# Four weight chunks of an input projection regrouped into two groups of 1024 columns, with three of eight row pairs in seven block products

### What does this kernel compute?

```python
h = rms_norm(x, norm_mix_pre[l])                 # 256 x 2048
proj = h @ w_in[l]
a_qkv, b_q, b_kv, b_gate, c_q, c_k, c_v, m_gate = jnp.split(proj, IN_OFFSETS, axis=-1)
a = a_qkv.reshape(bsz, seq, 3, N_DIL_GROUPS, A_HEADS, HEAD_DIM)    # q, k, v: 1536 columns each
o_a = dilated_attention(a[:, :, 0], a[:, :, 1], a[:, :, 2], rel_a)
...
```

### What does the change do?

The third key chunk and the three value chunks become `kv_a`: two groups of 1024 columns, 16 units each. In a group, units 0 and 1 are a row pair of the old kind (its two column halves), units 2 and 3 a row pair in seven block products, and so on three times; four old units end the group. Sums of token blocks are formed during the third query chunk. The transposes of that query chunk (group 0) and of the key chunk (group 1) come after unit 1 of a group. The loops over the second and third query and key chunks are written out.

```diff
-ORDER = [("qk_a", 6, CH), ("v_a", 3, CH), ("q_b", 2, CH), ("kv_b", 2, CH), ...
+ORDER = [("qk_a", 5, CH), ("kv_a", 4, CH), ("q_b", 2, CH), ("kv_b", 2, CH), ...
...
+KV_SEVEN = 3
+KV_UNITS = 2 * CH
+KV = [unit for n in range(KV_SEVEN)
+      for unit in ((False, 2 * n, 0), (False, 2 * n, 1), (True, 2 * n + 1, 0), (True, 2 * n + 1, 1))]
+KV += [(False, p, half) for half in range(2) for p in range(2 * KV_SEVEN, CH)]
+KV_OF = {U0["kv_a"] + KV_UNITS * g + 4 * n + 2: KV_SEVEN * g + n for g in range(2) for n in range(KV_SEVEN)}
+KV_MIXED = 4 * KV_SEVEN
...
 # TensorE
+        def kv_seven(g, n):
...
+            own(1, h_hi[:, odd, low], h_lo[:, odd, low], w4_hi[:, 0, :], w4_lo[:, 0, :]).then_inc(sem("unit_used"), 1)
+            pe.wait_ge(sem("lo_ready"), unit + 2)
+            product(kv_sum(g, 0, 0), h_hi[:, even, low], h_lo[:, even, low], w4_hi[:, 2, :], w4_lo[:, 2, :])
+            product(kv_sum(g, 1, 0), *sums(2), w4_hi[:, 3, :], w4_lo[:, 3, :]).then_inc(sem("unit_used"), 1)
+            pe.wait_ge(sem("kv_t_lo_ready"), 2 * number + 1)
+            own(5, *sums(3), kv_t_hi[:, 1, :], kv_t_lo[:, 1, :])
+            own(7, *sums(0), kv_t_hi[:, 0, :], kv_t_lo[:, 0, :]).then_inc(sem("kv_t_used"), 1)
+            pe.wait_ge(sem("kv_t_lo_ready"), 2 * number + 2)
+            own(6, *sums(1), kv_t_hi[:, 2, :], kv_t_lo[:, 2, :])
+            product(kv_sum(g, 0, 1), h_hi[:, even, high], h_lo[:, even, high], kv_t_hi[:, 3, :], kv_t_lo[:, 3, :]
+                    ).then_inc(sem("kv_t_used"), 1)
+
+        for g in range(2):
+            for j, (seven_products, p, half) in enumerate(KV):
+                if not seven_products:
+                    kv_eight(g, j, p, half)
+                elif half == 0:
+                    if j == 2:
+                        pe.wait_ge(sem("kv_s_lo_ready"), 1)
+                        pe.wait_ge(sem("tevac_v"), T0["kv_a"] + g)
+                        pe.wait_ge(sem("tevac_s"), T0["kv_a"] + g)
+                        pe.wait_ge(sem("evac_v"), V0["kv_a"] + 4 * g)
+                    kv_seven(g, (j - 2) // 4)
+                if j == 1 and g == 0:
+                    transposed(Pos(T0["kv_a"] - 1), stage_tiles(0), [("evac_v", V0["kv_a"]), ("evac_s", S0["kv_a"])])
+                elif j == 1:
+                    transposed(Pos(T0["kv_a"]), stage_tiles(1), [("evac_v", V0["kv_a"] + 2)], kv_sum(0, 0, 0))
...
 # ScalarE
+        for g in range(2):
+            for j in range(KV_UNITS):
+                n = U0["kv_a"] + KV_UNITS * g + j + LEAD
+                kv_prepare(n)
+                if n - 1 in KV_OF:
+                    for pair in range(2):
+                        act.wait_ge(sem("kv_t_sums"), 4 * KV_OF[n - 1] + 2 + 2 * pair)
+                        part = slice(2 * pair, 2 * pair + 2)
+                        act.activation(kv_t_hi[:, part, :], kv_t_sum[:, part, :], ACT.Copy).then_inc(
+                            sem("kv_t_hi_ready"), 1)
+                if j == 2 and g == 0:
+                    t_out(Pos(T0["kv_a"] - 1), q_a[:, 10:12, :])
+                elif j == 2:
+                    t_out(Pos(T0["kv_a"]), k_a[:, 10:12, :], kv_sum(0, 0, 0))
...
 # VectorE
+        def kv_prepare(n):
+
+            if n in KV_OF:
+                return
+            if n - 1 not in KV_OF:
+                split(Pos(n), n % RING)
+                return
+            number, rows = KV_OF[n - 1], plain_rows(raw)
...
+            dve.tensor_tensor(kv_t_sum[:, 1, :], rows[:, 1, :], rows[:, 0, :], ALU.subtract).then_inc(sem("kv_t_sums"), 1)
...
+            dve.tensor_tensor(kv_t_sum[:, 0, :], rows[:, 3, :], rows[:, 1, :], ALU.subtract).then_inc(sem("kv_t_sums"), 1)
+            kv_plain_rest(n - 1, slice(0, 1))
...
+            dve.tensor_tensor(kv_t_sum[:, 2, :], rows[:, 3, :], kv_t_sum[:, 1, :], ALU.subtract).then_inc(
+                sem("kv_t_sums"), 1)
...
+            dve.tensor_tensor(kv_t_sum[:, 3, :], rows[:, 2, :], kv_t_sum[:, 2, :], ALU.subtract).then_inc(
+                sem("kv_t_sums"), 1)
+            kv_plain_rest(n, slice(2, 4))
+            for pair in range(2):
+                dve.wait_ge(sem("kv_t_hi_ready"), 2 * number + pair + 1)
+                part = slice(2 * pair, 2 * pair + 2)
+                dve.tensor_tensor(kv_t_lo[:, part, :], kv_t_sum[:, part, :], kv_t_hi[:, part, :].bitcast(F32),
+                                  ALU.subtract).then_inc(sem("kv_t_lo_ready"), 1)
...
+        copy_out(stage[:, 0, 0, :], 2, C0["kv_a"], rstd_q[:, 0:1])
+        for g in range(2):
+            for j in range(KV_UNITS):
+                if j in (KV_HALF, KV_LAST):
+                    kv_evacuate(g, int(j == KV_LAST), 0)
+                kv_prepare(U0["kv_a"] + KV_UNITS * g + j + LEAD)
+                if j in (KV_HALF, KV_LAST):
+                    kv_evacuate(g, int(j == KV_LAST), 1)
+                if j == 2 and g == 0:
+                    t_out(Pos(T0["kv_a"] - 1), q_a[:, 8:10, :])
+                elif j == 2:
+                    t_out(Pos(T0["kv_a"]), k_a[:, 8:10, :], kv_sum(0, 0, 0))
+                if j == KV_MIXED - 1:
+                    kv_mix_in(g, 1)
+                    kv_mix_in(g, 2)
+                if j == KV_MIXED:
+                    kv_mix_in(g, 3)
+                    kv_mix_in(g, 4)
```

More of the change, by code:

```diff
@@ L50 @@
 CH = KC // UR
-ORDER = [("qk_a", 6, CH), ("v_a", 3, CH), ("q_b", 2, CH), ("kv_b", 2, CH), ("qk_c", 4, CH), ("v_c", 2, CH),
+ORDER = [("qk_a", 5, CH), ("kv_a", 4, CH), ("q_b", 2, CH), ("kv_b", 2, CH), ("qk_c", 4, CH), ("v_c", 2, CH),
          ("gate", 12, CH), ("branch", 4, 10), ("out", 4, CH),
@@ L63 @@
 UNITS_BEFORE_BRANCH = U0["branch"]
-V_OF = {"gate": 0, "branch": 6, "out": 2, "down0": 2, "down1": 2}
-S_OF = {"branch": 0, "out": 2, "down0": 0, "down1": 2, "gate": 2}
-T_OF = {"v_a": 0, "v_c": 0, "gate": 0, "out": 0, "up1": 0, "down0": 0, "down1": 0}
+V_OF = {"kv_a": 2, "gate": 0, "branch": 6, "out": 2, "down0": 2, "down1": 2}
+S_OF = {"kv_a": 0, "branch": 0, "out": 2, "down0": 0, "down1": 2, "gate": 2}
+T_OF = {"v_c": 0, "gate": 0, "out": 0, "up1": 0, "down0": 0, "down1": 0}
 V0, S0, T0 = {}, {}, {}
@@ L73 @@
     _s += 2 * HALVES[_n] if _n in HALVES else _c * S_OF.get(_n, 1)
-    _t += _c * T_OF.get(_n, 1)
+    _t += 1 if _n == "kv_a" else _c * T_OF.get(_n, 1)
 STORE_AT = 3
@@ L104 @@
 SUM_BLOCKS = {(1, 0): 0, (0, 1): 1, (1, 1): 2}
+KV_SEVEN = 3
+KV_UNITS = 2 * CH
+KV_COL = A_K + 2 * W
+KV = [unit for n in range(KV_SEVEN)
[3 more added lines that the diff above has]
+KV_MIXED = 4 * KV_SEVEN
+KV_HALF = KV_UNITS - (CH - 2 * KV_SEVEN) - 1
+KV_LAST = KV_UNITS - 1
 Pair = namedtuple("Pair", "kind s t o q_tile k_tile row row_step out first last")
@@ L159 @@
 SCALE_SLOT = by_slot(scale_slot(p) for p in range(NPAIR))
-STAGE_T = {1 - 3 * CH: 5, 10: 6, 22: 7, 28: 8, 35: 9, 41: 10, 53: 11, 59: 12, 65: 13}
+STAGE_T = {10: 6, 22: 7, 28: 8, 35: 9, 41: 10, 53: 11, 59: 12, 65: 13}
 STAGE_CHUNK = {6: 0, 7: 1, 10: 4, 11: 5, 12: 6, 13: 7}
-SLOTS = range(-3 * CH, NSLOT)
+SLOTS = range(NSLOT)
 BR_PAIR = [1, 0, 2]
@@ L179, in stage_steps @@
 def stage_steps(n):
-    return 5 + sum(slot < n for slot in STAGE_T)
+    return 6 + sum(slot < n for slot in STAGE_T)
 def pairs_transposed(n):
@@ L323, in trunk @@
     k_b = put("u", "k_b", [P, 4, SEQ], at=61440)
+    kv_mix = put("u", "kv_mix", [P, 4, W], at=36864)
+    kv_t_lo = put("u", "kv_t_lo", [P, 4, W], F32R, at=53248)
+    kv_t_sum = put("u", "kv_t_sum", [P, 4, W], at=53248)
+    kv_t_hi = put("f", "kv_t_hi", [P, 4, W], F32R, at=45056)
+    kv_s_hi = put("f", "kv_s_hi", [P, 4, KV_SEVEN, P], F32R, at=24576)
+    kv_s_lo = put("f", "kv_s_lo", [P, 4, KV_SEVEN, P], F32R, at=30720)
+    kv_s_sum = put("f", "kv_s_sum", [P, 4, KV_SEVEN, P], at=30720)
+    kv_h = put("f", "kv_h", [P, KV_SEVEN, 2, SEQ], at=12288)
     x_in = put("u", "x_in", [P, 2, D], at=0)
@@ L414, in seven_bank, with kv_sum, kv_own, kv_result @@
         return 4 * h + {1: 0, 5: 1, 6: 2, 7: 3}[product]
+    def kv_sum(g, half, t):
+        return 4 * g + 2 * half + t
+    def kv_own(g, product):
+        return 4 - 4 * g + {1: 0, 5: 1, 6: 2, 7: 3}[product]
+    def kv_result(g, half, t):
+        if g == 0 and half == 0:
+            return stage[:, 1, t, :]
+        first = W * (2 * g + half - 1)
+        return v_a[:, t, first:first + W]
     def plain_rows(weights):
@@ L430, in trunk @@
     BR_KC = [0, 4, 12]
-    LATE_DST = {5: (k_a, 8), 6: (q_b, 0), 7: (q_b, 4), 8: (cmp_t, 0), 9: (k_b, 0), 10: (q_c, 0), 11: (k_c, 0), 12: (q_c, 4),
+    LATE_DST = {6: (q_b, 0), 7: (q_b, 4), 8: (cmp_t, 0), 9: (k_b, 0), 10: (q_c, 0), 11: (k_c, 0), 12: (q_c, 4),
                 13: (k_c, 4)}
@@ L478, in chunk, with load_row, kv_group @@
                 load(u + j, (s0 + j) % RING, view, kc + UR * j, col, cols)
+        def load_row(u, slot, view, kc, col):
+            sp.wait_ge(sem("lo_ready"), u.count(1 - RING))
+            sp.dma_start(raw[:, slot, :, :].rearrange("p k n -> p (k n)"), view[:, kc, col:col + 2 * W]).then_inc(
+                sem(f"raw_loaded{slot}"), 16)
```

(193 more changed lines are left out.)

### What did one profiled run look like?

The page is one execution under the profiler, slowest core; times in us unless marked ns, Lnnn a source line. Parts: engine busy times, 40 slices in busy tenths (PEclk is TensorE's granted clock), DMA queues, the critical chain, the costliest instruction groups (busy, mean ns, idle before and its releaser), DMA issues.

```text
span 1687.9 us, 23860 instructions
## 1 busy us (share of the span) xinstructions
PE 1676.5 (99%) x8444; PEld 1394.2 (83%) x8444; DVE 1095.9 (65%) x1556; ACT 881.9 (52%) x1318; POOL 61.0 (4%) x114
## 2 busy tenths in 40 slices
PE   9999999999999999999999999999999999999998
PEld 7888888888888888788888878888888888888886
DVE  6444456765655554465666576767978566668798
ACT  6443446866665665444444464545555445455553
POOL 1000011100110101000000000000000000000000
PEclk9999999999999999999999999999999999999999
DMA  8666665766666769667777657666666666667664
GB/s 270 192 188 185 197 190 147 198 173 167 175 178 173 211 178 310 216 198 251 272 225 229 192 166 249 188 189 183 213 197 209 201 183 186 194 181 264 209 210 149
DMA packets 163539, 341.13 MB, mean 202 GB/s; under 512 B 11648, under 2 KB 14672, under 8 KB 162928
## 3 DMA queue, kind: packets, MB, share of 16 engines
q1 hardware_dynamic: 156944, 319.27, 61.3%
q0 software_dynamic: 6368, 20.54, 5.3%
q10 hardware_dynamic: 128, 0.03, 0.0%
HBM read 329.21 MB, written 10.58 MB: 201 GB/s over the span
## 4 chain that ended last, share of the span: by engine, by line
PE 96%; DVE 2%; DMA 1%; issue 1%; ACT 0%; SPq 0%; DVEq 0%; ACTq 0%
PE ps L1158 13%; PE ps L871 11%; PE ps L873 11%; PE ps L872 11%; PE ps L1162 6%; PE ps L686 6%; PE ps L688 6%; PE ps L687 6%; PE ps L1202 4%; PE ps L1204 4%; PE ps L1203 4%; PE ps L1217 2%; PE ps L1219 2%; PE ps L1218 2%; PE ps L936 1%; PE ps L958 1%
## 5 line engine op out<-in xcount | busy, mean ns | idle before, releaser
L1782 DVE TENSOR_TENSOR w_lo<-raw,w_hi 128x1024 fp32r<-128x1024 f32 x524 | 636.2, 1223 | 465.9 <-ACT w_hi L1291 454.7
L1291 ACT ACTIVATE w_hi<-raw 128x1024 fp32r<-128x1024 f32 x547 | 575.0, 1057 | 499.2 <-PE ps L688 145.3
L871 PE MATMUL ps<-w_hi,h_all 128*128 128x512 f32 (+1 forms) x800 | 314.7, 393 | 0.0
L873 PE MATMUL ps<-w_hi,h_all 128*128 128x512 f32 (+1 forms) x800 | 309.1, 386 | 0.0
L872 PE MATMUL ps<-w_lo,h_all 128*128 128x512 f32 (+1 forms) x800 | 308.9, 386 | 0.0
L1158 PE MATMUL ps<-h_all,w_hi 128*128 128x512 f32 x960 | 301.6, 395 | 0.0
L1162 PEld LDWEIGHTS ps<-h_all,w_lo 128*128 128x128 f32 x960 | 180.4, 188 | 42.6
L1162 PE MATMUL ps<-h_all,w_lo 128*128 128x256 f32 x960 | 188.9, 278 | 0.0
L871 PEld LDWEIGHTS ps<-w_hi,h_all 128*128 128x128 f32 x800 | 150.3, 188 | 36.1 <-issue 7.5
L873 PEld LDWEIGHTS ps<-w_hi,h_all 128*128 128x128 f32 x800 | 150.2, 188 | 30.4
L872 PEld LDWEIGHTS ps<-w_lo,h_all 128*128 128x128 f32 x800 | 150.4, 188 | 28.3
(11 more groups left out here) (358 smaller groups left out, 1955.5 us busy)
## 6 DMA issues: line engine op xcount, KB each, us to landing
raw<-in_w_in_dram SPq DMA_DIRECT2D x239, 512.0 KB, 3.9
raw<-in_w_down_dram SPq DMA_DIRECT2D x128, 512.0 KB, 4.5
raw<-in_w_up_dram SPq DMA_DIRECT2D x124, 512.0 KB, 4.0
raw<-in_w_out_dram SPq DMA_DIRECT2D x32, 512.0 KB, 4.3
bias<-bias_table POOLq DMA_DIRECT2D x72, 128.0 KB, 4.1
raw<-in_w_branch_b_dram SPq DMA_DIRECT2D x16, 512.0 KB, 5.8
raw<-in_w_branch_c_dram SPq DMA_DIRECT2D x16, 512.0 KB, 5.5
gate_dram<-stage SPq DMA_DIRECT2D x12, 512.0 KB, 6.2
```

The lines of the kernel that those rows point to most:

```text
L871: pe.matmul(acc, h_hi[:, kc, tok], w_hi[:, slot, k, 0:cols], start=kc == 0, stop=False)
L873: mm = pe.matmul(acc, h_lo[:, kc, tok], w_hi[:, slot, k, 0:cols], start=False, stop=kc == KC - 1)
L1291: act.activation(w_hi[:, slot, :, :], raw[:, slot, :, :], ACT.Copy).then_inc(sem("hi_ready"), 1)
L1782: dve.tensor_tensor(w_lo[:, slot, :, :], raw[:, slot, :, :], w_hi[:, slot, :, :].bitcast(F32), ALU.subtract).then_inc(sem("lo_ready"), 1)
```

### How long did it take before?

| | |
|---|---|
| median of 3 runs | 1688.7 us (1688.25 to 1689.23) |
| profiled execution | 1689.16 us, span 1687.9 us |
| granted TensorE clock | 0.999 |
| TensorE matmul busy | 1676.5 us (99%) |
| VectorE busy | 1095.9 us (65%) |
| ScalarE busy | 881.9 us (52%) |
| TensorE's share of the chain that ended last | 96% |

### What was expected?

The prediction took TensorE to bound the kernel throughout; 4.1 us saved against new waits of 3.3 and 4.5 us and some 0.3 us for handing over gave +4.0 us, 1692.7 us, with a range from 1689.8 to 1695.8 us.

### Faster or slower?

Change in run time: +0.4%.

The changed kernel took 1695.42 us (median of 6 runs, 1693.28 to 1696.98) against 1688.43 us (6 runs, 1687.77 to 1689.23) for the kernel before: a ratio of 1.004, 95% interval 1.0028 to 1.0053. It is slower by 7.0 us, though TensorE has 18 matmuls fewer. The profiled execution took 1693.28 us, its span is 1691.6 us, the mean granted clock 0.998.

The account below looks back on a forecast made before the run.

Parts of the forecast that it names:

- The saving of 18 matmuls at 0.227 us, 4.1 us: On TensorE's path: three matmuls fewer in each of six row pairs, 18 x 0.227 = 4.1 us less.
- A new wait per group, set by what VectorE does ahead of the copy: Before each group's first seven-product block TensorE waits for VectorE's copy of transposed tiles, queued behind other work: 3.3 and 4.5 us.
- Waits of 3.3 and 4.5 us with 0.3 us for handing over: First group: VectorE through at 9.8 us, TensorE there at 6.5; second group: through at 11.0 us; some 0.3 us handing over.
- Later blocks without a wait, since 10.2 us of TensorE stand against 9.6 us of VectorE: Seven-product blocks after the first of a group: 10.2 us of TensorE for 9.6 us of VectorE, so no wait.
- The rival, VectorE done with its sums in time and 2.2 us of wait left twice: In both groups only the earlier 2.2 us remain, 4.4 against 4.1 us: about 1689.0 us; chance of within 0.2%: 0.38.
- The sum, -4.1 + 3.3 + 4.5 + 0.3 = +4.0 us: Whole kernel: matmuls saved, two new waits and handing over give +4.0 us, 1692.7 us; chance of slower by over 0.2%: 0.55.

### Why was the prediction right on the direction and short on the size?

**The main cause.** The kernel is slower because TensorE has to wait in each of the two groups, ahead of its first seven-product block, until VectorE has copied the tiles that TensorE transposed just before; VectorE comes to that copy only after the sums of that block and the splits of two more units. The waits are 2.6 and 4.0 us between matmuls, 7.0 us in all with the weight loads, and behind the longer one nine matmuls run at half the granted clock for another 1.7 us. The 18 matmuls that the change saves are worth 4.1 us. With the transposes after unit 0 and the copies ahead of VectorE's last remainders, and nothing else changed, both waits went and the kernel took 1684.5 us, 4.5 us less than the kernel before it on the same chip (1689.05).

**The saving of 18 matmuls at 0.227 us, 4.1 us: right.** With both waits taken away the regrouped part of the kernel took 110.0 us against 114.1 us before the change.

**A new wait per group, set by what VectorE does ahead of the copy: right.** With the copies moved ahead of two weight splits, and the transposes left where they were, the waits were 0.8 and 1.7 us in place of 2.6 and 4.0, and the kernel took 1688.2 us, level with the kernel before.

**Waits of 3.3 and 4.5 us with 0.3 us for handing over: right in order, too large by about a microsecond.** The prediction added up durations, 10.2 us of VectorE from the first difference to the end of the copy. The trace has 9.5 us (124.91 to 134.40), as independent operations overlap a little: differences that last 0.69 us start 0.60 us apart. An operation that needs the result of the one just ahead starts later, 0.72 us behind it. Waits and handing over came to 7.0 us instead of 8.1 us.

**Later blocks without a wait, since 10.2 us of TensorE stand against 9.6 us of VectorE: right.** Neither trace of the changed kernel shows a third wait in the groups, and none was left once the two were gone.

**The rival, VectorE done with its sums in time and 2.2 us of wait left twice: near the truth in the first group alone.** There the remainders of the sums ended at 131.52, ahead of the transposes (131.88), and what was left in front of TensorE was the splits and the copy, 2.6 us; in the second group they ended 1.0 us after the transposes, and the wait was 4.0 us.

**The sum, -4.1 + 3.3 + 4.5 + 0.3 = +4.0 us: the step that failed.** It had no term for the clock. Behind the 4.0 us wait the granted clock was 0.50, and nine matmuls started 0.43 us apart. With matmuls of no use in the waits, the waits as long as before, the clock stayed at 1.00 and the kernel took 1692.0 us, against 1693.6 us for the changed kernel on the same chip. Traced, the sum is -4.1 + 7.0 + 1.7 = +4.6 us, and the regrouped part agrees, 118.7 us against 114.1 us before. That +4.0 lies so near it is partly luck: the waits were put 1.1 us too long, and 1.7 us of clock were missing. The measured median, 1695.42 us, lies only 0.4 us below the upper end of the range.

**What stays open.** The medians moved by 7.0 us in the first comparison and by 4.5 us when both kernels ran again (1693.59 against 1689.05), and both traces are of executions near the lower end. The mean clocks tell two kinds of execution of the changed kernel apart. Six of the twelve list 0.996 and took 1695.06 to 1696.98 us; the other six list 0.997 or 0.998 and took 1693.15 to 1694.10 us. Four of the longer kind are in the first set and two in the second, which is why its median is higher. Of the other kernels (the one before, and those with the waits taken away, shortened or filled) no listed execution is below 0.998. A mean clock lower by 0.002 is, by an estimate from the two levels, 3.4 us of lost time (1.7 to 5.1 with the rounding), and the longer kind took about 2.4 us more. So more time at half clock can account for the rest of the 7.0 us, and it came only with the unfilled waits of 2.6 and 4.0 us; behind which wait it lies, and why some executions have it, is not shown, as none of the longer ones was traced. The Trainium skill ("TensorE: Matmul & The Clock Gate", section "What's actually happening") says of the slow matmuls at a kernel's start that one kernel shows different numbers of them from run to run. No trace here shows such a variation behind a wait: the two have about nine each.

### What carries over to other kernels?

Where a change saves work on the engine that sets the time, look for each wait that this engine did not have before, and add up what stands ahead of the awaited instruction in the other engine's program order; a copy that nothing waited for may now be the last thing waited for. Moving that copy, and what it needs, a few places ahead can be worth more than the saving itself: here 9.1 us (1693.59 to 1684.52) against a saving of 4.1 us. A wait on TensorE may cost more than its length, so its matmuls behind the wait are to be read together with the granted clock.

### What did the runs show of the hardware that was not expected?

Behind the wait of 4.0 us the granted clock was at 0.50 in both traces of the changed kernel; behind the waits of 2.6 us, and of 0.8 and 1.7 us in the run with the copies moved ahead, it stayed at 1.00. Seventeen matmuls whose results nobody reads, in a wait of the same length, kept it at 1.00, so more work made the kernel 1.6 us faster. VectorE's independent operations of 0.69 us start 0.60 us apart, and one that needs the result of the one just ahead starts 0.72 us behind it, so that eleven operations took 9.5 us where their durations add up to 10.2 us.
